# When the kept rows of a decoder's window state are copied: from routing to the projections

## The chip, the core and the metric

The kernel runs on one core of a Trainium2 chip. The metric is device time in microseconds (us) of one execution; the number quoted for a kernel is the median of its runs.

## What is computed

The reference is one layer of a hybrid decoder for a prompt of 1024 tokens and a sample group of eight sequences with four new tokens each. Cut to what matters here:

```
qa, ka, va, qb, kb, vb = project(x, norm1_g, w_in, ...)      # 3072 columns in six segments of 512
o  = [diff_attention(qa, ka, va) ; dilated_window_attention(qb, kb, vb)]
h  = x + W_out o
y  = h + PEER(rms_norm(h))                                   # route to 16 of 16384 experts for each of 8 heads
k_ext = concatenate([state_b_k, kb], axis=1)                 # for the sample group
v_ext = concatenate([state_b_v, vb], axis=1)
return ..., k_ext[:, -2048:], v_ext[:, -2048:]               # the updated window states
```

The last line is what the change is about. Each of the eight sequences has a k and a v state of 2048 rows of 512 numbers (4 MB each, sixteen in all). The updated state is the old one without its first four rows, followed by the four new rows: 2044 rows are kept, 4088 KB of each state, and are copied from one place in device memory to another.

## The kernel before, in words

The program is a sequence of phases with a barrier of all engines after each (`phase` in `build`, L2306): constants, `project`, a small scalar column, `attend_both`, `sample_and_route`, `gates_and_experts`. Nothing of one phase overlaps the next, except transfers that nobody has to wait for.

The constants' phase also copies the 96 padding rows of x, 4 KB each and all contiguous, to the scratch `mix` (L80).

**`project`** (L85) makes the six column segments of the projection for nine tiles of 128 tokens: the loop over segments is outside, that over tiles inside. In a segment of q or k (`QK`, segments 0, 1, 3, 4) a tile goes through PE (24 products), ACT (squares and a copy out of the banks, L375 and L376), DVE (the norm, L305 to L316), PE again (transposes, L256), ACT (a copy of the transposed tile, L384) and then SP, which stores it. Products use three slots by turns, two of them for tiles 0 to 7 and the third for tile 8. The body of ACT for tile n makes the split of tile n's inputs, takes the products of tile n-1, and copies the transposed q or k of tile n-2. Before it writes the transposed tile again, ACT waits until the store of the same slot, two tiles back, has landed:

```
act.wait_ge(qkT_in_psum, nth(c, m, slot) + 1)
since(act, qkT_stored[slot], stores(QK, c, m, slot))
nc.scalar.copy(qkT[slot]..., bank[:, 5 + slot, :]).then_inc(qkT_ready, 1)
```

SP's queue carries, in the order of the program: the weights of two segments ahead (L194, two halves of 1024 KB in rows of 2 KB), for k and v the stores of the tile by token (L210 and L206, 256 KB in 128 rows of 2 KB), and for q and k the store of the transposed tile (L212, 256 KB in 512 rows of 512 bytes). With 16 DMA engines that is 32, 8 and 32 rows for each engine and transfer. POOL's queue carries the nine loads of x (L226), each of which waits for an earlier tile's scaling; then POOL has nothing more to do until attention, where it loads the pages of values (L634).

**`sample_and_route`** (L986) runs over nine tiles n: the output projection, the norm, the routing scores of tile n, and DVE's selection of the 16 best of each head, one tile behind. Eight of the tiles also carry one sequence of the sample group through window attention. SP loads the tile's rows (L1171, L1148, L1174), stores h (L1179) and others. POOL loads the window's values (L1201), stores the small attention output (L1210), and after `h_ready` of tile b calls `move_state` (L977) for k and v of sequence b; the last two sequences' moves wait for the last load of the mixed rows. `move_state` issues two transfers on POOL's queue: the kept rows as 64 rows of 65408 bytes (L982) and the four new rows (L983). At the end POOL waits for all 32 transfers (L1220), and then the phase's barrier follows.

Of the kernel before, what the change touches and what calls it, by code (L numbers as in the profile page):

```python
# [17 lines left out]
D = 1024  # L18
KD = D // P
SEQ = 1024  # L20
DB, DQ = 8, 4
# [5 lines left out]
SEG = 512  # L27
# [15 lines left out]
def since(eng, sem, value):  # L43

    if not isinstance(value, int) or value > 0:
        eng.wait_ge(sem, value)
# [35 lines left out]
            sp.wait_ge(pad_zeroed, 16)  # L82


def project(nc, io, sems, ident, bank):  # L85

# [3 lines left out]
    with ExitStack() as ctx:  # L92
# [129 lines left out]
        @block.gpsimd  # L222
        def _(pool):
            for t in range(TILES):
                since(pool, xs_ready, t - 1)
                pool.dma_start(x_rows[t % 2][:, :], io["x"][t * P:(t + 1) * P, :]).then_inc(x_loaded[t % 2], 16)  # L226

        @block.tensor
        def _(pe):
# [744 lines left out]
LAST = PAIRS - HALFK  # L974


def move_state(pool, io, which, b, moved):  # L977

    state, out, new = (io[name] for name in (("state_k", "win_k_out", "kb"), ("state_v", "win_v_out", "vb"))[which])
    kept = (STATE - DQ) * SEG  # L980
    src, dst = state[b, :, :].rearrange("s c -> (s c)"), out[b, :, :].rearrange("s c -> (s c)")
    pool.dma_start(dst[0:kept].rearrange("(a c) -> a c", a=64), src[DQ * SEG:].rearrange("(a c) -> a c", a=64)).then_inc(moved, 16)  # L982
    pool.dma_start(out[b, STATE - DQ:, :], new[SEQ + b * DQ:SEQ + (b + 1) * DQ, :]).then_inc(moved, 16)  # L983


def sample_and_route(nc, io, sems, ident, bank, weights, chosen, picksT):  # L986

# [1 line left out]
    with ExitStack() as ctx:  # L991
# [3 lines left out]
        def sem(name):  # L995
            return sems(f"{name}_r")
# [100 lines left out]
        state_moved = sem("state_k_moved")  # L1097
# [99 lines left out]
        @block.gpsimd  # L1197
        def _(pool):
            def load_v(b):
                since(pool, values_done, b)  # L1200
                pool.dma_start(vbuf[:, :, :].rearrange("p j c -> p (j c)"), io["win_v"][b, :, :]).then_inc(v_loaded, 16)  # L1201
                pool.dma_start(v_new[:, :], io["vb"][SEQ + b * DQ:SEQ + (b + 1) * DQ, :]).then_inc(v_new_loaded, 16)

            pool.wait_ge(new_loaded, 32)
            load_v(0)
            for b in range(DB):
                if b + 1 < DB:
                    load_v(b + 1)
                pool.wait_ge(o_ready, b + 1)
                pool.dma_start(io["mix"][SEQ + b * DQ:SEQ + (b + 1) * DQ, SEG:D], o[:, :]).then_inc(o_stored, 16)  # L1210
                if b < DB - 2:
                    pool.wait_ge(h_ready, b + 1)
                    move_state(pool, io, 0, b, state_moved)
                    move_state(pool, io, 1, b, state_moved)
            pool.wait_ge(m_loaded, 16 * N)
            for b in range(DB - 2, DB):
                move_state(pool, io, 0, b, state_moved)
                move_state(pool, io, 1, b, state_moved)
            pool.wait_ge(o_stored, 16 * DB)
            pool.wait_ge(state_moved, 64 * DB)  # L1220

        @block.tensor
        def _(pe):
# [1075 lines left out]
def build(nc, io):  # L2299

    with ExitStack() as ctx:
        bank = ctx.enter_context(nc.psum_tensor("banks", [P, 8, 512], F32))
        ident = ctx.enter_context(nc.sbuf_tensor("ident", [P, P], F32))[:, :]
        neg_lam = ctx.enter_context(nc.sbuf_tensor("neg_lambda", [P, 1], F32))[:, :]

        def phase(run, *args):  # L2306
            own = []

            def sems(name):
                own.append(nc.alloc_semaphore(name=name))  # L2310
                return own[-1]

            run(nc, io, sems, *args)

            nc.clear_and_free_semaphores(own)
            nc.all_engine_barrier()

        phase(load_constants, ident)
        phase(project, ident, bank)
        phase(lambda_column, neg_lam)  # L2320
        phase(attend_both, ident, bank, neg_lam)
        chosen = (ctx.enter_context(nc.sbuf_tensor("expert_tok", [P, GT, P], U32)),
                  ctx.enter_context(nc.sbuf_tensor("picks_gate_tok", [P, GT, P], F32)),
                  ctx.enter_context(nc.sbuf_tensor("s_expert", [P, P // PACK], U32)),
                  ctx.enter_context(nc.sbuf_tensor("s_gate", [P, P // PACK], F32)))
        with ExitStack() as held:
            y_tok_space = held.enter_context(nc.sbuf_tensor("y_tok_space", [P, 2 * D], F32))[:, :]
            picksT = y_tok_space[:, 0:3 * ND].rearrange("p (j t) -> p j t", j=3)
            with ExitStack() as early:
                weights = (early.enter_context(nc.sbuf_tensor("w_out_sb", [P, KD, D], F32)),  # L2330
                           early.enter_context(nc.sbuf_tensor("w_q_sb", [P, KD, D], F32)),
                           early.enter_context(nc.sbuf_tensor("sub_keys_sb", [P, PH, 2, P], F32)))
                phase(sample_and_route, ident, bank, weights, chosen, picksT)
            phase(gates_and_experts, bank, chosen, picksT, y_tok_space)


# [124 lines left out]
```

## Time and profile before

| | |
|---|---|
| median of 3 runs | 3398.7 us (3398.31 to 3405.39) |
| the profiled execution, its own time | 3406.61 us |
| span from its first to its last instruction | 3404.9 us |
| PE busy | 3049.2 us, 90% of the span |
| DVE busy | 2648.7 us, 78% |
| ACT busy | 1196.1 us, 35% |
| POOL busy | 1262.9 us, 37% |
| mean DMA rate | 292 GB/s |
| granted TensorE clock, mean | 0.959 |

The span is shorter than the execution's own time by 1.7 us, which lie outside the first and last instruction. Shares of busy time are means over stages with different limits; the stages are looked at one by one below. A granted clock of 1.00 is the level of 2.4 GHz, 0.50 the level of 1.2 GHz.

### The profile page before, as it was taken

The page shows a single profiled execution, that of the slowest core. Times are in us where ns is not written, and L with a number is a line of the kernel's source. Part 1 is how long each engine was busy: PE and PEld are TensorE (multiplying, and loading weights), DVE is VectorE, ACT ScalarE, POOL GpSimd, SP SyncE. Part 2 cuts the span into 40 slices and gives each one's busy share as a digit, 9 for nine tenths or more (in the row PEclk, how much of TensorE's full clock was granted, in tenths as well). Part 3 has the DMA queues.
Part 4 walks back from the last instruction along what each step waited for, and adds up shares of the span by engine and source line. Part 5 has one row for each costly group of instructions (what it writes and reads, how often), then busy time and mean ns, then how long its engine had stood idle before and what let it go on. Part 6 is the DMA issues. An engine that isn't in the chain of part 4 may idle for free. (4 is left out here: it accounts for less than half of the span.)

```text
span 3404.9 us, 56974 instructions
## 1 busy us (share of the span) xinstructions
PE 3049.2 (90%) x20007; PEld 2554.0 (75%) x20007; DVE 2648.7 (78%) x6155; ACT 1196.1 (35%) x2248; POOL 1262.9 (37%) x1184
## 2 busy tenths in 40 slices
PE   6999689898389884774999999999999999999998
PEld 5788445555266653674889898999999998989897
DVE  6545456453069999995899898989898989989898
ACT  5544244554133332995323131322222222313131
POOL 0000123333000000001465656666565656565654
PEclk9999789999699997998999999999999999999999
DMA  4322689998688846379999999999999999999997
GB/s 155 119 70 74 210 315 371 347 349 276 246 293 296 310 158 223 100 198 322 361 346 345 349 344 353 348 350 355 334 354 340 359 350 345 346 347 344 349 350 265
DMA packets 397790, 992.98 MB, mean 292 GB/s; under 512 B 37057, under 2 KB 163906, under 8 KB 394242
## 3 DMA queue, kind: packets, MB, share of 16 engines
q0 software_dynamic: 147040, 595.54, 48.1%
q1 hardware_dynamic: 248178, 383.51, 32.5%
q10 hardware_dynamic: 2368, 11.54, 0.9%
q8 instruction: 88, 1.44, 0.2%
q14 instruction: 116, 0.95, 0.1%
HBM read 911.55 MB, written 146.41 MB: 311 GB/s over the span
## 5 line engine op out<-in xcount | busy, mean ns | idle before, releaser
L2030 PE MATMUL banks<-x_hi,u_hi 128*128 128x320 f32 x2048 | 635.0, 310 | 38.6 <-ACT gelu L2162 29.4
L2030 PE MATMUL banks<-x_hi,u_lo 128*128 128x320 f32 x2048 | 634.7, 310 | 0.0
L2030 PE MATMUL banks<-x_lo,u_hi 128*128 128x320 f32 x2048 | 634.7, 310 | 0.0
L1991 POOL DMA_INDIRECT uv_row<-in_v_rows,expert_tok x384 | 493.3, 1285 | 352.2 <-DVE y_tok_space L2222 244.1
L1991 POOL DMA_INDIRECT uv_row<-in_u_rows,expert_tok x384 | 500.6, 1304 | 319.3 <-DVE dots L2196 219.4
L2222 DVE SCALAR_TENSOR_TENSOR y_tok_space<-uv_row,share,y_tok_space 128x1024 f32<-128x1024 f32 x415 | 532.8, 1284 | 2.9 <-DMA uv_row<-in_v_rows,expert_tok 0.7
L2196 DVE CUSTOM_DVE_ANT_0 uv_row<-uv_row,x_tok 128x1024 f32<-128x1024 f32 x416 | 507.4, 1223 | 0.3 <-issue 0.3
L2047 PE MATMUL banks<-v_hi,coef_hi 128*128 128x512 f32 x1280 | 499.1, 390 | 5.1 <-issue 5.1
L2047 PE MATMUL banks<-v_lo,coef_hi 128*128 128x512 f32 x1280 | 498.9, 390 | 0.0
L2047 PE MATMUL banks<-v_hi,coef_lo 128*128 128x512 f32 x1280 | 498.4, 389 | 0.0
L2030 PEld LDWEIGHTS banks<-x_hi,u_hi 128*128 128x128 f32 x2048 | 386.4, 189 | 40.2 <-issue 29.6
L2105 ACT CAST coef_hi<-gelu 128x640 fp32r<-128x640 f32 x128 | 93.2, 728 | 874.5 <-DVE gelu L2185 874.5
L2030 PEld LDWEIGHTS banks<-x_lo,u_hi 128*128 128x128 f32 x2048 | 386.3, 189 | 1.2
L2030 PEld LDWEIGHTS banks<-x_hi,u_lo 128*128 128x128 f32 x2048 | 386.2, 189 | 0.0
L634 POOL DMA_DIRECT2D values_ps<-in_cache_v x256 | 138.9, 543 | 649.4 <-issue 640.7
L2047 PEld LDWEIGHTS banks<-v_hi,coef_hi 128*128 128x128 f32 x1280 | 240.7, 188 | 54.4 <-issue 5.3
L2047 PEld LDWEIGHTS banks<-v_hi,coef_lo 128*128 128x128 f32 x1280 | 240.7, 188 | 50.3
L2047 PEld LDWEIGHTS banks<-v_lo,coef_hi 128*128 128x128 f32 x1280 | 240.7, 188 | 48.9
L2162 ACT ACTIVATE gelu<-banks 128x320 f32<-128x320 f32 x256 | 112.1, 438 | 419.0 <-PE banks L2030 410.7
L2239 DVE TENSOR_TENSOR y_dense<-y_dense,banks 128x512 f32<-128x512 f32 x192 | 131.9, 687 | 145.5 <-PE banks L2047 143.9
L2061 PE MATMUL banks<-gated_i,onehot_i 128*128 128x128 f32 x1280 | 162.9, 281 | 71.1 <-issue 40.3
L2061 PEld LDWEIGHTS banks<-gated_i,onehot_i 128*128 128x128 f32 x1280 | 150.4, 193 | 83.9 <-issue 83.9
(263 smaller groups left out, 5123.3 us busy)
## 6 DMA issues: line engine op xcount, KB each, us to landing
keys_ps<-in_cache_k SPq DMA_DIRECT2D x256, 256.0 KB, 6.8
values_ps<-in_cache_v POOLq DMA_DIRECT2D x256, 256.0 KB, 6.1
uv_raw<-in_u SPq DMA_DIRECT2D x128, 512.0 KB, 6.8
uv_raw<-in_v SPq DMA_DIRECT2D x128, 512.0 KB, 6.7
scratch_gates<-stage SPq DMA_DIRECT2D x10, 4096.0 KB, 30.1
gates<-scratch_gates SPq DMA_DIRECT2D x128, 320.0 KB, 6.0
out_win_k_out<-in_state_k POOLq DMA_DIRECT2D x8, 4088.0 KB, 14.4
out_win_v_out<-in_state_v POOLq DMA_DIRECT2D x8, 4088.0 KB, 26.7
```

The lines of the kernel that those rows point to most:

```text
L634: pool.dma_start(vbuf[r][:, i, :], io["cache_v"][ds(page, 1), :, :].rearrange("a p c -> (a p) c")).then_inc(v_loaded[r], 16)
L1991: pool.indirect_dma_start(out=rows[n % ROWS][:, :], out_offset=None, in_=io["u_rows" if kind == "u" else "v_rows"], in_offset=bass.Indirec ...
L2030: ins = nc.tensor.matmul(bank[:, c, 0:CH], u[r][a][:, k * P:(k + 1) * P], x2[b][:, k, c * CH:(c + 1) * CH], start=(k == 0 and a == b), sto ...
L2047: ins = nc.tensor.matmul(to, coef[j][a][:, q * P:(q + 1) * P], v[j][b][:, cols], start=(j == 0 and a == b and (first or not held)), stop=( ...
L2061: ins = nc.tensor.matmul(bank[:, 2 * (g % 4) + j // 4, (j % 4) * P:(j % 4 + 1) * P], row1[g % RING][:, j, :], row2[g % RING][:, j, :], sta ...
L2105: nc.scalar.copy(coef[i % BLK][0][:, :], w[i % 2][:, :]).then_inc(coef_hi, 1)
L2162: nc.scalar.activation(w[i % 2][:, c * CH:(c + 1) * CH], bank[:, c, 0:CH], ACT.Gelu).then_inc(gelu_done, 1)
L2196: nc.vector.tensor_tensor_reduce(rows[n % ROWS][:, :], rows[n % ROWS][:, :], x_tok[q % 2][:, :], 1.0, 0.0, ALU.mult, ALU.add, dots[:, grp ...
L2222: nc.vector.scalar_tensor_tensor(out, row, by, out, ALU.mult, ALU.add).then_inc(unit_done, 1)
L2239: nc.vector.tensor_tensor(out, out, bank[:, 2 + n % 2, :], ALU.add).then_inc(y_added, 1)
```

## The change

`move_state` is divided. `keep_state` issues the transfer of the kept rows, now written as 1022 rows of 1024 numbers, and `project` calls it sixteen times on POOL's queue, behind the last load of x. `add_to_state` issues the transfer of the new rows and stays where `move_state` was called. The kept rows have a semaphore of their own that lives from `project` to the end of `sample_and_route`, where POOL waits for it.

```diff
@@ project, gpsimd
             for t in range(TILES):
                 since(pool, xs_ready, t - 1)
                 pool.dma_start(x_rows[t % 2][:, :], io["x"][t * P:(t + 1) * P, :]).then_inc(x_loaded[t % 2], 16)
+            for b in range(DB):
+                for which in range(2):
+                    keep_state(pool, io, which, b, kept_moved)
@@
-def move_state(pool, io, which, b, moved):
+def keep_state(pool, io, which, b, kept_moved):
 
-    state, out, new = (io[name] for name in (("state_k", "win_k_out", "kb"), ("state_v", "win_v_out", "vb"))[which])
+    state, out, _ = state_of(io, which)
     kept = (STATE - DQ) * SEG
     src, dst = state[b, :, :].rearrange("s c -> (s c)"), out[b, :, :].rearrange("s c -> (s c)")
-    pool.dma_start(dst[0:kept].rearrange("(a c) -> a c", a=64), src[DQ * SEG:].rearrange("(a c) -> a c", a=64)).then_inc(moved, 16)
+    pool.dma_start(dst[0:kept].rearrange("(a c) -> a c", c=D), src[DQ * SEG:].rearrange("(a c) -> a c", c=D)).then_inc(kept_moved, 16)
+
+
+def add_to_state(pool, io, which, b, moved):
+
+    _, out, new = state_of(io, which)
     pool.dma_start(out[b, STATE - DQ:, :], new[SEQ + b * DQ:SEQ + (b + 1) * DQ, :]).then_inc(moved, 16)
@@ sample_and_route, gpsimd
                 if b < DB - 2:
                     pool.wait_ge(h_ready, b + 1)
-                    move_state(pool, io, 0, b, state_moved)
-                    move_state(pool, io, 1, b, state_moved)
+                    add_to_state(pool, io, 0, b, state_moved)
+                    add_to_state(pool, io, 1, b, state_moved)
...
-            pool.wait_ge(state_moved, 64 * DB)
+            pool.wait_ge(state_moved, 32 * DB)
+            pool.wait_ge(kept_moved, 32 * DB)
@@ build
         phase(load_constants, ident)
-        phase(project, ident, bank)
+        kept_moved = nc.alloc_semaphore(name="state_rows_kept")
+        phase(project, ident, bank, kept_moved)
...
-                phase(sample_and_route, ident, bank, weights, chosen, picksT)
+                phase(sample_and_route, ident, bank, weights, chosen, picksT, kept_moved, signals=[kept_moved])
```

## Rows read from the trace of the kernel before

In these rows q0 is POOL's queue and q1 is SP's. A packet is what one DMA engine moves in one record; "share of 16 engines" is the time that packets took, as a share of 16 engines over the stretch.

**Rows 1.** By stage: us; busy PE, PEld, DVE, ACT, POOL; clock, DMA share, GB/s.

```profile
100.00:350.00 250.00, 243.28 (x1118) 200.38 (x1119) 126.61 (x158) 110.78 (x172) 0.00 (x0) 1.00 0.27 90
965.00:1297.00 332.00, 292.88 (x2077) 214.13 (x2076) 319.71 (x1681) 106.82 (x261) 19.81 (x39) 0.94 0.70 247
1365.00:3404.90 2039.90, 1943.81 (x11268) 1778.15 (x11268) 1817.09 (x2929) 654.81 (x1155) 1082.29 (x843) 0.99 0.91 328
```

**Rows 2.** DVE's wait for the output projection in routing: total us, times, longest us.

```profile
DVE h_rows_r L1527 <- PE banks L1311: 3.2, 2, 2.2
```

**Rows 3.** The v state copies: issues, and time from issue to landing.

```profile
L982 POOL DMA_DIRECT2D out_win_v_out<-in_state_v x8: 501/506/506, 955.3 to 1300.0; - x8
...
DMA to landing us min/median/max: 25.8/27.5/52.5
```

**Rows 4.** DVE's timeline where routing ends and the experts begin.

```profile
1363.41 0.19 DVE L1682 TENSOR_TENSOR s_gate<-top_exps_r,gate_sum_r 128x32 f32<-128x32 f32 x1
1365.21 0.49 DVE L2247 TENSOR_SCALAR neg_i<-y_tok_space 128x640 f32<-128x640 f32 x1 [1.61 <-PEq L2316]
```

**Rows 5.** PE's longest wait in the projections from 60 us on.

```profile
PE banks L247 <- DVE x_lo L293: 8.6, 8, 1.7
```

**Rows 6.** DMA from 64 to 365 us: SP's queue, and the q/k stores.

```profile
q1 hardware_dynamic: 25776, 24.38, 24.6%
...
scratch_qkT<-qk_T SPq DMA_DIRECT2D x33, 256.0 KB, 2.4
```

**Rows 7.** POOL's timeline between the last load of x and attention.

```profile
63.23 0.53 POOL L226 DMA_DIRECT2D x_rows<-in_x  x1 [6.28 <-DVE x_scaled L280]
403.92 2.31 POOL L634 DMA_DIRECT2D values_ps<-in_cache_v  x4 [340.16 <-issue]
```

**Rows 8.** ACT's timeline in the first column segment: the q/k copies.

```profile
81.48 0.57 ACT L384 COPY qk_T<-banks 128x512 f32<-128x512 f32 x1
...
88.28 0.57 ACT L384 COPY qk_T<-banks 128x512 f32<-128x512 f32 x1
```

**Rows 9.** SP's issues in the same stretch, four merged.

```profile
68.17 21.09 SPq L212 DMA_DIRECT2D scratch_qkT<-qk_T  x4
```

**Rows 10.** DMA from 970 to 979 us, copies beside one SP load: packets by queue.

```profile
q0 software_dynamic: 46, 3.01, 101.1%
q1 hardware_dynamic: 46, 0.09, 3.9%
```

**Rows 11.** SP's stores of h in routing: issues and landing times.

```profile
L1179 SPq DMA_DIRECT2D scratch_h_rows<-h_rows_r x9: 319/443/662, 941.5 to 1323.2; - x9
...
DMA to landing us min/median/max: 4.4/13.2/24.7
```

**Rows 12.** DMA at the start of the kernel: packets by size.

```profile
DMA packets 176, 0.46 MB, mean 100 GB/s; under 512 B 32, under 2 KB 160, under 8 KB 160
...
scratch_mix<-in_x SPq DMA_DIRECT2D x1, 384.0 KB, 3.3
```

**Rows 13.** DMA from 966.9 to 969.9 us, POOL's queue alone: packets by size.

```profile
DMA packets 64, 1.05 MB, mean 352 GB/s; under 512 B 32, under 2 KB 48, under 8 KB 48
```

**Rows 14.** DMA from 638 to 640.4 us: POOL's page loads beside SP's 512-byte rows.

```profile
DMA packets 474, 0.90 MB, mean 376 GB/s; under 512 B 51, under 2 KB 283, under 8 KB 474
...
q0 software_dynamic: 238, 0.77, 87.6%
q1 hardware_dynamic: 236, 0.13, 18.8%
```

**Rows 15.** SP's timeline, second column segment: its first and last k store.

```profile
109.04 0.34 SPq L210 DMA_DIRECT2D out_ka<-h_normed  x1
...
155.52 0.35 SPq L210 DMA_DIRECT2D out_ka<-h_normed  x1
```

**Rows 16.** Granted clock around the restart after the projections, columns as in rows 1.

```profile
395.00:400.00 5.00, 4.33 (x21) 3.92 (x20) 2.40 (x9) 3.23 (x6) 0.00 (x0) 0.50 0.86 297
400.00:405.00 5.00, 4.58 (x30) 1.85 (x31) 3.54 (x14) 1.25 (x5) 1.02 (x2) 0.96 0.16 53
```

More of the change, by code:

```diff
@@ L82, in _, with project @@
             sp.wait_ge(pad_zeroed, 16)
-def project(nc, io, sems, ident, bank):
+def project(nc, io, sems, ident, bank, kept_moved):
     with ExitStack() as ctx:
@@ L974, with state_of, sample_and_route @@
 LAST = PAIRS - HALFK
-def move_state(pool, io, which, b, moved):
-    state, out, new = (io[name] for name in (("state_k", "win_k_out", "kb"), ("state_v", "win_v_out", "vb"))[which])
+def state_of(io, which):
+    return (io[name] for name in (("state_k", "win_k_out", "kb"), ("state_v", "win_v_out", "vb"))[which])
+def keep_state(pool, io, which, b, kept_moved):
+    state, out, _ = state_of(io, which)
     kept = (STATE - DQ) * SEG
     src, dst = state[b, :, :].rearrange("s c -> (s c)"), out[b, :, :].rearrange("s c -> (s c)")
-    pool.dma_start(dst[0:kept].rearrange("(a c) -> a c", a=64), src[DQ * SEG:].rearrange("(a c) -> a c", a=64)).then_inc(moved, 16)
+    pool.dma_start(dst[0:kept].rearrange("(a c) -> a c", c=D), src[DQ * SEG:].rearrange("(a c) -> a c", c=D)).then_inc(kept_moved, 16)
+def add_to_state(pool, io, which, b, moved):
+    _, out, new = state_of(io, which)
     pool.dma_start(out[b, STATE - DQ:, :], new[SEQ + b * DQ:SEQ + (b + 1) * DQ, :]).then_inc(moved, 16)
-def sample_and_route(nc, io, sems, ident, bank, weights, chosen, picksT):
+def sample_and_route(nc, io, sems, ident, bank, weights, chosen, picksT, kept_moved):
     with ExitStack() as ctx:
@@ L1212, in _ @@
                     pool.wait_ge(h_ready, b + 1)
-                    move_state(pool, io, 0, b, state_moved)
-                    move_state(pool, io, 1, b, state_moved)
+                    add_to_state(pool, io, 0, b, state_moved)
+                    add_to_state(pool, io, 1, b, state_moved)
             pool.wait_ge(m_loaded, 16 * N)
             for b in range(DB - 2, DB):
-                move_state(pool, io, 0, b, state_moved)
-                move_state(pool, io, 1, b, state_moved)
+                add_to_state(pool, io, 0, b, state_moved)
+                add_to_state(pool, io, 1, b, state_moved)
             pool.wait_ge(o_stored, 16 * DB)
-            pool.wait_ge(state_moved, 64 * DB)
+            pool.wait_ge(state_moved, 32 * DB)
+            pool.wait_ge(kept_moved, 32 * DB)
         @block.tensor
@@ L2304, in build, with phase @@
         neg_lam = ctx.enter_context(nc.sbuf_tensor("neg_lambda", [P, 1], F32))[:, :]
-        def phase(run, *args):
-            own = []
+        def phase(run, *args, signals=()):
+            own = list(signals)
             def sems(name):
```

## The prediction

> **What bounds the kernel now.** The stages first, because every phase ends at a barrier. In the projections PE is busy for 243.3 of 250 us at the full clock, while the DMA engines are busy for 0.27 of the time and POOL for none; in routing DVE is the limit, 319.7 of 332 us; in the experts PE, with DMA at 0.91 [rows 1]. So the change takes work from a stage that DVE bounds and gives it to one that PE bounds, where the DMA engines look idle. Then I asked whether the copies hold anything up where they are now. DVE's waits in routing have one entry that leads to a transfer: 3.2 us for the output projection, whose second half of the mixed rows comes late behind the copies [rows 2]. At the end the last copy is issued at 1300.0 and the slowest lands after 52.5 us, at 1352.5 [rows 3]; DVE ends its work at 1363.4, and the experts start 1.8 us later [rows 4]. The barrier waits for DVE, not for the copies.
>
> Last I read the projections. From 60 us on PE's longest wait is 8.6 us in all, for DVE's split [rows 5]; no wait for a store appears, as a q/k store lands in 2.4 us and SP's queue takes 24.6% of the DMA engines [rows 6]. That freedom is what the change spends.
>
> **What it removes from routing.** Sixteen issues and 67 MB of copies. I take 3 us of gain, the wait of [rows 2]; the bounds are 0 and 12.3, DVE's whole idle time [rows 1]. POOL saves 8 us of issuing (16 x 0.506 [rows 3]), worth nothing, as its next load there waits for PE. The 16 transfers of new rows stay. The wait for `kept_moved` comes over 700 us after the copies: nothing. If that cover were gone, DVE's end at 1363.4 would still come later than any of it.
>
> **What it adds to the projections.** Sixteen issues of 0.5 us follow the load of x at 63.2; POOL is idle from there to 403.9 [rows 7], so they cost POOL nothing, and nothing queued behind them on POOL is due before that. The copies start when that load has landed, about 68 us.
>
> *How large are the packets?* The source now says rows of 4 KB. But both sides are one contiguous piece of memory, and the trace has two such transfers. The 96 padding rows of 4 KB are moved in 16 packets of over 8 KB (176 less 160, 384 KB in all, so 24 KB each) [rows 12]. The four new rows of 2 KB go, on POOL's queue, in 16 packets of under 2 KB, beside 16 large ones of the copies (1.05 MB over 16: 65408 bytes) [rows 13]. In both the rows of the source are gone and the piece has been cut anew into sixteenths. 4088 KB cut into sixteenths and those into pieces under 64 KB gives 64 pieces of 65408 bytes, just what is there now. I expect the same 65408-byte packets, four for each engine and state, 64 for each engine in all.
>
> *How long do the copies take?* In 9 us with copies on every engine there were 46 packets, 101.1% of 16 x 9 us: 3.16 us each [rows 10]. The slowest store of h, eight packets of 4 KB for each engine, met a copy each time and took 24.7 us: 3.09 [rows 11]. I take 3.1, so 64 x 3.1 = 198 us. Bounds: 2.9, as a full DMA share in the experts would be 328/0.91 = 360 GB/s [rows 1]; and 3.3, from the last state's 16 turns in its 52.5 us [rows 3].
>
> *What do SP's transfers get in that time?* In the same 9 us SP's queue passed 46 packets to the copies' 46 [rows 10]: one for one, whatever their size. With 512-byte rows of SP beside 4 KB packets of POOL it is nearly so: 0.77 MB are 188 of the large, 0.13 MB some 250 of the small [rows 14]. So beside copies a q/k store of 32 rows for each engine takes 32 turns, 32 x 3.1 = 99 us instead of 2.4.
>
> The Trainium skill ("DMA: Bandwidth & Descriptors", Queues, rings and completion order) says that each DMA engine goes round the queues by packets of typically 9 to 17 descriptors. With that a store would need two to four turns; the sum goes by one row for each turn [rows 10, 11].
>
> *What is queued behind.* The q/k store issued at 68.2 [rows 9] lands near 168, the next one, of about 75, near 268; by then the copies' 64 turns are over as well (68 + 198, and 2 us for the 64 small packets). ACT's copy of 81.5 needs the first of these, that of 88.3 the second [rows 8]. ACT works in order, so behind its wait stand the next split, which PE's next products need, and the next copy out of the banks; DVE and PE follow. The copy of 88.3 happens at 268: 180 us late. PE meanwhile finishes the tile that it has begun (5.8 us, from eight tiles in 46.5 us [rows 15]) and needs some 3 us of ACT and DVE to restart, so 177. After the last long idle time the clock stood at 0.50 with PE busy and at 0.96 five us later [rows 16]: bounds 0 and 8, I take 4. I count no further stall for weights: they are asked for two segments ahead, and SP asks for the next after the copies. With the copies gone at 268, the rest of the projections and all later phases run as before, shifted.
>
> **The sum.** 177 + 4 - 3 = +178 us. The profiled execution took 3406.6, which lies 7.9 over the median of 3398.7; I put the sum on the median: **3576 us** (the profiled one would be 3584). Its own range is 3560 to 3605: 64 x 2.9 takes 12 off, 64 x 3.3 adds 13, the clock 4 either way, and I leave 8 to 12 more above for the 7.9 that one execution can differ.
>
> **The rivals.** *The packets are really 4 KB.* For it: the source; against it: [rows 12, 13]. A turn then costs 3.1 x 4096/65408 = 0.19 us. A q/k store takes 32 x 0.22 = 7 us, with SP's own 0.03 (18.8% of 16 x 2.4 us over 236 packets [rows 14]); a row store 8 x 0.3 = 2.4; a segment's weights 64 x 0.3 = 19. The second segment needs 9 x 9.4 + 19 = 104 us of SP's queue instead of 52: +52; the fourth, partly, +10; buffers give 7 back. +55 - 3: 3451, bounds 3420 and 3490.
>
> *An engine takes a dozen of SP's small rows in one turn* beside 65408-byte packets, a case that [rows 10] do not hold, as SP's rows there are of 2 KB. A q/k store is then 3 turns, 9.3 us, a row store one, weights 6: until 266 the kernel makes the rest of the first segment (5 x 9.3 = 46) and the second (9 x 12.4 + 19 = 131), and stands near 165 of the old schedule: +90 with the rest, 3486. That is what the rule of the Trainium skill (same page and section) would give.
>
> *The copies hide, and it is not slower.* SP's work for a tile must stay under PE's 5.8 us beside the copies; a k tile with its two transfers decides. At 4 KB packets that needs about eight small rows for each turn, so 1.5 + 2 us; then the stores land in time and only the 3 us of routing are left: 3396. The one for one of [rows 14] speaks against it. More than 3 us of gain would need DVE's other idle time, which follows PE.
>
> **How the numbers follow.** Chances: 0.62 for the forecast, 0.18 for 4 KB packets, 0.10 for a dozen rows a turn, 0.10 for hidden copies. The range 3440 to 3605 holds the forecast's own range (0.59), the dozen (0.10) and the upper part of the 4 KB case (0.11). 0.2% is 6.8 us, about what a measurement of this kernel can tell from no change. Slower by more: the first three, 0.90; within it 0.07, faster 0.03, from the last.
>
> **What would show it.** Right: the kept copies landing up to some 200 us after issue; as many packets over 8 KB as before; a q/k store with a landing near 100 us; PE all but idle from about 92 to 270 with DMA full; projections ending some 178 us later; routing about 3 us shorter. Wrong: some 15000 more packets, all under 8 KB, and stalls of ten to fifty us in the second and fourth segment instead (the packets were 4 KB); stores of 9 us beside 65408-byte packets (several rows a turn); PE unbroken through the projections (hidden).

## The result, and the profile after

The changed kernel takes 3590.6 us (median of 4 runs, 3587.1 to 3594.9) against 3401.6 us before on the same terms; the ratio is 1.0554, with a 95% interval of 1.0541 to 1.0567. The profiled executions took 3587.1 and 3406.6 us, +180.5. The forecast was 3576, +178.

First the stages: the windows of the changed kernel, in the columns of [rows 1].

```profile
90.00:178.00 88.00, 8.92 (x28) 6.95 (x28) 3.41 (x5) 2.81 (x5) 0.00 (x0) 0.54 1.01 332
178.00:265.00 87.00, 8.73 (x28) 6.78 (x28) 3.41 (x5) 2.80 (x5) 0.00 (x0) 0.54 1.00 330
265.00:275.00 10.00, 0.00 (x0) 0.00 (x0) 0.00 (x0) 1.42 (x2) 0.00 (x0) 0.50 0.47 163
275.00:280.00 5.00, 0.52 (x1) 0.50 (x2) 4.00 (x3) 2.89 (x4) 0.00 (x0) 0.50 0.18 52
280.00:285.00 5.00, 5.00 (x15) 3.87 (x14) 3.95 (x6) 3.52 (x4) 0.00 (x0) 0.59 0.18 52
285.00:290.00 5.00, 5.00 (x26) 4.12 (x25) 2.06 (x4) 1.73 (x4) 0.00 (x0) 1.00 0.00 0
290.00:545.00 255.00, 245.42 (x1127) 201.98 (x1125) 120.77 (x150) 108.13 (x169) 0.00 (x0) 1.00 0.27 90
```

From 90 to 265 us the DMA engines are full, PE has 18 us of work, and its granted clock is 0.54 on the mean and 0.50 from 265 to 280; after 290 the projections run as before, at the full clock and a DMA share of 0.27. What held PE is read from ACT's timeline, the copies of the transposed q and k:

```profile
159.42 0.59 ACT L387 COPY qk_T<-banks 128x512 f32<-128x512 f32 x1 [77.96 <-DMA scratch_qkT<-qk_T]
...
245.13 0.59 ACT L387 COPY qk_T<-banks 128x512 f32<-128x512 f32 x1 [81.99 <-DMA scratch_qkT<-qk_T]
...
273.58 0.59 ACT L387 COPY qk_T<-banks 128x512 f32<-128x512 f32 x1 [24.73 <-DMA scratch_qkT<-qk_T]
...
280.26 0.57 ACT L387 COPY qk_T<-banks 128x512 f32<-128x512 f32 x1
```

In the kernel before, the copies of these tiles went at 81.5 and 88.3 [rows 8] and the next at 94.7. Each now waits for a store of the same slot: 78.0, 82.0 and 24.7 us. The copy that comes third is 178.9 us late, and behind it the waits for transfers are gone.

Who held the stores is in the DMA view from 110 to 150 us (q0 is POOL's queue, q1 SP's):

```profile
DMA packets 484, 12.81 MB, mean 320 GB/s; under 512 B 48, under 2 KB 290, under 8 KB 290
...
q0 software_dynamic: 242, 12.69, 96.9%
q1 hardware_dynamic: 242, 0.12, 1.0%
```

Of 484 packets, 290 are under 8 KB, so 194 are large: 12.69 MB over 194 are 65.4 KB each, 96.9% of 16 x 40 us over 194 is 3.20 us. The other 48 of POOL's 242 are under 512 bytes: the signals that end a transfer, 16 for each. SP's queue passed 242. In the trace's records of this stretch each of the 48 is 4 bytes long, and 240 of POOL's 242 packets start 21 to 27 ns after the start of a row of SP's. So the queues alternate packet by packet and not in runs of several, and the small signals count as turns.

The copies' landing (issue to landing, line L990) and the packets of the whole execution:

```profile
L990 POOL DMA_DIRECT2D out_win_v_out<-in_state_v x8: 498/498/502, 64.3 to 71.3; - x8
...
DMA to landing us min/median/max: 15.9/111.4/201.7
```

The last of them is issued at 71.3, and 201.7 us later it is 273.0: where the third wait of ACT ends. The page counts

```profile
DMA packets 397791, 992.98 MB, mean 277 GB/s; under 512 B 37058, under 2 KB 163907, under 8 KB 394243
```

that is, one packet more than the page of the kernel before (397790; under 8 KB 394242): the rows written as 4 KB are still 65408-byte packets, 64 for each state.

Last the end of routing, DVE's timeline, to be set beside [rows 4], and its wait of [rows 2] in the same stretch 182 us later:

```profile
1544.09 0.19 DVE L1696 TENSOR_TENSOR s_gate<-top_exps_r,gate_sum_r 128x32 f32<-128x32 f32 x1
1545.91 0.49 DVE L2261 TENSOR_SCALAR neg_i<-y_tok_space 128x640 f32<-128x640 f32 x1 [1.63 <-PEq L2330]
```

```profile
DVE h_rows_r L1541 <- PE banks L1325: 2.2, 1, 2.2
```

Routing ends 180.7 us later than before, the experts start 180.7 later and the span ends 180.5 later. POOL's first page load in attention was already 181.1 us behind [rows 7]:

```profile
585.01 2.32 POOL L637 DMA_DIRECT2D values_ps<-in_cache_v  x4 [513.17 <-issue]
```

So the whole loss arises in the projections, and routing gives nothing back that a run could tell: the wait for the late mixed rows is 2.2 us instead of 3.2.

### The profile page after: what moved, and what is told of

Read it like the earlier page. It is cut to its first block and busy times, and to the rows that moved or that the text cites. A ratio compares the mean times of both kernels' runs of the same rounds, so it can differ in the third digit from the quotient of the medians.

```text
span 3585.4 us, 56974 instructions
## 1 busy us (share of the span) xinstructions
PE 3054.7 (85%) x20007; PEld 2559.3 (71%) x20007; DVE 2647.7 (74%) x6155; ACT 1195.8 (33%) x2248; POOL 1261.0 (35%) x1184
## 5 line engine op out<-in xcount | busy, mean ns | idle before, releaser
L250 PE MATMUL banks<-w_hi,x_hi 128*128 128x512 f32 x432 | 176.2, 408 | 187.5 <-DVE x_lo L296 186.4
L250 PEld LDWEIGHTS banks<-w_hi,x_hi 128*128 128x128 f32 x432 | 83.6, 193 | 207.1 <-DVE x_lo L296 188.4
```

The source lines that it names most:

```text
L250: ins = nc.tensor.matmul(bank[:, slot, :], x[slot][a][:, k, :], w[c % 2][b][:, k // KH, k % KH, :], start=(k == 0 and a == b), stop=(k == ...
```

## The experiments

The theory: each DMA engine takes a packet from POOL's queue and one from SP's in turn, so that a store's time is its rows for each engine times the time of a packet of the copies; PE is held until the copies are over. The rivals: the 67 MB cost time by themselves, through bandwidth; or the stores wait until what was queued ahead of them is done; and, for what the change could have brought, that routing is slowed by the copies as a whole. Medians, with the kernel before run on the same chip:

| kernel | us | before | ratio, 95% interval |
|---|---|---|---|
| pieces of at most 4096 bytes | 3746.9 | 3403.5 | 1.1012 (1.0995 to 1.1029) |
| pieces of at most 16 KB | 3577.8 | 3403.5 | 1.0520 (1.0502 to 1.0538) |
| only the k states in the projections | 3487.3 | 3403.5 | 1.0242 (1.0227 to 1.0258) |
| no kept rows copied | 3403.0 | 3403.5 | 1.0000 (0.9991 to 1.0009) |
| true rows of 4096 bytes | 3479.0 | 3402.7 | 1.0221 (1.0205 to 1.0236) |
| true rows of 8192 bytes | 3531.4 | 3402.7 | 1.0375 (1.0359 to 1.0391) |
| sixteen copies paced, 65408 bytes | 3482.6 | 3402.7 | 1.0238 (1.0224 to 1.0252) |
| sixteen copies paced, 4096 bytes | 3483.2 | 3402.7 | 1.0230 (1.0216 to 1.0244) |
| eight copies apart, 4096 bytes | 3421.9 | 3402.2 | 1.0059 (1.0044 to 1.0074) |
| eight copies apart, 65408 bytes | 3427.5 | 3402.2 | 1.0075 (1.0061 to 1.0089) |
| stores on two queues | 3579.8 | 3403.7 | 1.0510 (1.0493 to 1.0528) |
| rows of 8176 bytes | 3622.2 | 3403.7 | 1.0647 (1.0629 to 1.0665) |

### What leaving routing is worth

```diff
-            for b in range(DB):
-                for which in range(2):
-                    keep_state(pool, io, which, b, kept_moved)
...
-            pool.wait_ge(kept_moved, 32 * DB)
```

> The kept rows are not copied at all (that part of the output is left out); the new rows are. It shows the whole that the place of the copies can be worth. By my theory the copies in routing cost 3 us (the wait for the late mixed rows): 3396 to 3399, at most 12 us under the kernel before. By the rival that the copies slow routing through memory as a whole, 20 us or more under it. The projections are as before, 361 us.

Without any of the copies the kernel takes the same time as before within 0.1%. The wait of [rows 2] shrinks to 1.0 us in the window 963 to 1295, and the median does not see it:

```profile
DVE h_rows_r L1537 <- PE banks L1321: 1.0, 1, 1.0
```

The expected 3396 to 3399 was missed. The kernel before hides the copies completely, and no place for them can gain more than some 3 us (0.09% of 3403, the bound of the interval). My 3 us was the upper end of what can be there, not the middle.

### Half of the copies

```diff
             for b in range(DB):
-                for which in range(2):
-                    keep_state(pool, io, which, b, kept_moved)
+                keep_state(pool, io, 0, b, kept_moved)
...
+                    keep_state(pool, io, 1, b, kept_moved)
                     add_to_state(pool, io, 1, b, state_moved)
```

> Only the eight k states are copied in the projections, in packets of 65408 bytes; the v states stay in routing as before. By my theory the stall ends when the copies end, so it loses 32 of its 64 packets on each engine, 32 x 3.15 = 101 us: about 80 us over the kernel before, 3480 (3470 to 3490). The first store still takes about 90 us, the second lands with the end of the copies. If the stall were a cost of each store, whatever the copies behind it, one wait of 78 us and a second of about the same would remain, and the time would be 3560 or more.

Measured 3487, +84. ACT's timeline:

```profile
161.66 0.59 ACT L386 COPY qk_T<-banks 128x512 f32<-128x512 f32 x1 [79.08 <-DMA scratch_qkT<-qk_T]
...
173.17 0.59 ACT L386 COPY qk_T<-banks 128x512 f32<-128x512 f32 x1 [7.79 <-DMA scratch_qkT<-qk_T]
```

The first wait is 79.1 us, as with all sixteen; the second ends with the copies after 7.8, and there is no third. The end of the copies sets the loss, not a price for each store.

### The size of a packet

Two runs cut the contiguous piece smaller; two more made each state two transfers, its even and its odd rows, so that no side is contiguous:

```diff
-    pool.dma_start(..., src[DQ * SEG:].rearrange("(a c) -> a c", c=D)).then_inc(kept_moved, 16)
+    pool.dma_start(..., src[DQ * SEG:].rearrange("(a c) -> a c", c=D), max_dma_last_dim=4096).then_inc(kept_moved, 16)
```
```diff
+    row = 1024
+    rows_to, rows_from = dst[0:kept].rearrange("(a c) -> a c", c=row), src[DQ * SEG:].rearrange("(a c) -> a c", c=row)
+    for odd in range(2):
+        pool.dma_start(rows_to[odd::2, :], rows_from[odd::2, :]).then_inc(kept_moved, 16)
```

(16384 in place of 4096 for the second, row = 2048 for rows of 8192 bytes.)

> The changed kernel with each copy cut into packets of at most 4096 bytes; nothing else differs. By my theory (an engine passes a packet of the copies and then about one row of SP's, so a store's time goes with the size of the copies' packets) a q/k store takes 7 us beside the copies instead of some 90, no wait of ACT is above 10 us, and the time is 3451 us, between 3420 and 3490. By the first rival (the 67 MB themselves take the engines' time, and SP gets a share by bytes) nothing changes: 3580 to 3595, with waits of about 80 us. By the second (SP's stores are served only when the copies in front of them are over) the same 3580 to 3595.

> The same with packets of at most 16 KB (16352 bytes). By my theory a q/k store takes 22 to 26 us beside the copies, seven to nine tiles are made in the 200 us of the copies instead of two, and the time lies between those of 4 KB and of 64 KB, at 3540 to 3565. By both rivals 3580 to 3595.

> Each state is copied by two transfers, its even and its odd rows of 4096 bytes, so that a side is no longer one contiguous piece and the packets are true rows of 4 KB that start at multiples of 4096 bytes. With pieces of at most 4096 bytes cut from the whole, the packets were of 8176 bytes, took 0.72 us on the mean, and the copies lasted over 400 us. If it was the odd length (8176 bytes, no multiple of 64) that made them slow, rows of 4096 bytes take about 0.2 us beside SP's, a q/k store 7 us, and the time is the 3451 us of my prediction's rival (3420 to 3490). If each packet between two places of device memory has a cost of its own whatever its alignment, a 4 KB packet takes 0.36 us or more, the copies at least 16 x 1022 x 0.36 / 16 = 368 us, and the time is that with 8176 bytes, 3747, or longer.

> The same with rows of 8192 bytes, 511 of each state in two transfers: as long as the packets of 8176 bytes within 0.2%, but at multiples of 8192 bytes. If the odd length was the cause: packets near 8192/65408 x 3.15 = 0.39 us, a q/k store 14 us, copies over in 200 to 230 us, 3470 to 3540 us. If size alone: 0.72 us, copies of over 400 us, near 3747 (3700 to 3790).

Read in order of size. The DMA view from 90 to 120 us, with pieces of 16 KB, rows of 8 KB and rows of 4 KB:

```profile
q0 software_dynamic: 631, 9.70, 91.6%
q1 hardware_dynamic: 635, 0.31, 3.5%
```

```profile
q0 software_dynamic: 1253, 9.59, 92.8%
q1 hardware_dynamic: 1253, 0.63, 6.9%
```

```profile
q0 software_dynamic: 1996, 7.90, 90.1%
q1 hardware_dynamic: 1937, 0.96, 13.8%
```

One for one at each size (631 to 635, 1253 to 1253, 1996 to 1937). The pace of the tiles follows: ACT's copies with 16 KB, and with rows of 8 KB:

```profile
102.78 0.58 ACT L387 COPY qk_T<-banks 128x512 f32<-128x512 f32 x1 [20.61 <-DMA scratch_qkT<-qk_T]
...
129.59 0.58 ACT L387 COPY qk_T<-banks 128x512 f32<-128x512 f32 x1 [23.09 <-DMA scratch_qkT<-qk_T]
```

```profile
87.08 0.59 ACT L387 COPY qk_T<-banks 128x512 f32<-128x512 f32 x1 [5.49 <-DMA scratch_qkT<-qk_T]
...
99.44 0.59 ACT L387 COPY qk_T<-banks 128x512 f32<-128x512 f32 x1 [8.64 <-DMA scratch_qkT<-qk_T]
```

A q/k tile takes 86 us beside packets of 64 KB (159.4 to 245.1), 27 beside 16 KB, 12 beside 8 KB; beside rows of 4 KB it is 9.0 (83.8 to 92.8). Both rivals said that size changes nothing; as the cause of the long store they fall. What the amount of the copies costs by itself is seen below, where they are paced. With rows of 8 KB and of 4 KB the times of 3531 and 3479 are inside the ranges that the theory gave, and a packet of 4 KB took 0.22 us (90.1% of 16 x 30 us over 1996), not the 0.36 of the rival. The total falls less than the store, 3591, 3578, 3531, 3479: the copies last 205 to 250 us at each size, and k tiles and weights now come into that time. With rows of 8 KB, DVE waited 110.7 us in all for stores of ka and ACT 78.6 for those of q and k. With 16 KB I gave 3540 to 3565 and missed: a wait of 67.6 us for the store of ka, queued behind 2 MB of weights, was not in my estimate.

With the limit of 4096 bytes the result went the other way: 3747. The page shows 404958 packets and 402434 under 8 KB, 8191 more of these than with the change; that is 512 for each state, so 4088 KB / 512 = 8176 bytes each, and not 4096. They were slow, and POOL's queue ran full:

```profile
q0 software_dynamic: 608, 4.84, 97.7%
q1 hardware_dynamic: 540, 0.26, 4.4%
```

```profile
472.60 0.76 POOL L990 DMA_DIRECT2D out_win_v_out<-in_state_v  x1 [397.61 <-issue]
```

97.7% of 16 x 30 us over 608 packets is 0.77 us, against 0.36 with rows of 8192 bytes (92.8% over 1253), the few signals counted in. The sixteenth copy could be issued only after 397.6 us. To see whether the odd length does that, the rows were given 8176 bytes (row = 2044):

> As with rows of 8192 bytes (3531 us, 0.37 us a packet), even and odd rows by two transfers, but the rows have 8176 bytes, 512 of each state, so that they start at odd multiples of 16 bytes. With the limit of 4096 bytes the trace had packets of 8176 bytes as well, which took 0.72 us, and the time was 3747. If the odd starts made those slow, these take 0.7 us too and the time is near 3747 (3690 to 3800). If what was slow there is that such a packet is two pieces of 4088 bytes, these run like the rows of 8192: 3531 (3515 to 3550).

3622 lies between both, and both expectations miss (3690 to 3800, 3515 to 3550). From 90 to 120 us:

```profile
q0 software_dynamic: 928, 7.07, 83.0%
q1 hardware_dynamic: 922, 0.46, 21.4%
```

83.0% of 480 us over 928 packets is 0.43 us, and SP's 922 packets take 21.4% where 1253 took 6.9%. Rows of 8176 bytes are slower than rows of 8192 and slow SP's rows too; the rest, from 0.43 to 0.77, stays open. That a recorded packet there is two pieces of 4088 bytes would fit POOL's stop: with rows of 4096 bytes, 64 for each engine and state, POOL's queue filled as well (one issue waited 217.1 us), with 32 rows of 8192 or 8176 bytes it did not. It is argued, not shown.

### Two queues for the stores

```diff
-   sp.dma_start(io["qkT"][at:at + 4, :, r].rearrange("b p t -> p b t"), qkT[slot][:, :, :]).then_inc(qkT_stored[slot], 16)
+   sp.dma_start(io["qkT"][at:at + 2, :, r].rearrange("b p t -> p b t"), qkT[slot][:, 0:2, :]).then_inc(qkT_stored[slot], 16)
...
+   act.wait_ge(qkT_ready, nth(c, m, slot) + 1)
+   act.dma_start(io["qkT"][at:at + 2, :, ds(tile(m, slot) * P, P)].rearrange("b p t -> p b t"), qkT[slot][:, 2:4, :]).then_inc(qkT_stored[slot], 16)
```

> The changed kernel, but each q/k store is divided: SP stores its first half (16 rows for each DMA engine), ACT the second half on its own queue. In the changed kernel POOL's queue passed 242 packets between 110 and 150 us, 48 of them of 4 bytes, and SP's queue 242. If an engine takes a packet from every queue in turn, the two halves run side by side, 17 turns of 40/(242/16) = 2.6 us each: a store takes about 45 us instead of 86, two more tiles are made while the copies last, and the time falls by about 12 us, to 3578 (3568 to 3586). If the engine only gives the copies every second turn, whatever the number of other queues, a store still takes about 86 us and the time stays at 3590 (3586 to 3596).

The DMA view from 110 to 150 us; q10 is ACT's queue:

```profile
q0 software_dynamic: 253, 13.41, 101.2%
q1 hardware_dynamic: 253, 0.12, 1.0%
q10 hardware_dynamic: 253, 0.12, 1.0%
```

```profile
121.84 0.59 ACT L387 COPY qk_T<-banks 128x512 f32<-128x512 f32 x1 [40.00 <-DMA scratch_qkT<-qk_T]
...
167.19 0.59 ACT L387 COPY qk_T<-banks 128x512 f32<-128x512 f32 x1 [40.93 <-DMA scratch_qkT<-qk_T]
...
216.54 0.59 ACT L387 COPY qk_T<-banks 128x512 f32<-128x512 f32 x1 [44.99 <-DMA scratch_qkT<-qk_T]
```

253, 253 and 253: a packet from each queue in turn. A tile takes 45 and 49 us instead of 86, and the time is 3580, as expected. This is the clearest evidence for the mechanism: the same copies, the same bytes, and the store is about twice as fast because it stands in two queues.

### Pacing the copies

```diff
             for b in range(DB):
                 for which in range(2):
+                    pool.wait_ge(made, 8 + (b * 2 + which) * 13 // 5)
                     keep_state(pool, io, which, b, kept_moved)
```

> The changed kernel with its 65408-byte packets, but POOL waits before each of the sixteen copies for a product of the projections (the 8th, then about every 2.6th, so one copy in 15 us). By my theory a copy holds an engine for four turns, 12.6 us, in which a q/k store passes five rows of its 32 and then goes through at once: no wait of ACT is above 10 us, since the same slot is written again after 11.6 us. 3405 us (3400 to 3430), as the kernel before or a little slower. If 67 MB in the projections cost time by themselves (memory, weights that come late), the time is 3440 or more.

> The same pacing with true rows of 4096 bytes. If such rows move at the rate of the large packets, a q/k store beside them takes 7 us and nothing waits: 3402 us (3397 to 3408), the same as the kernel before. If a 4 KB packet takes 0.36 us or more, a state takes 23 us where the next one is due in 15, the copies run together and last some 370 us, and the time is 3480 or more.

3483 for both, where I had 3405 and 3402: a miss, and the same one at both sizes. For the first the rival's condition (3440 or more) came true: sixteen copies in the projections cost some 80 us in both forms, and as true rows of 4096 bytes without pacing too (3479), which points at their amount. The large packets, issued back to back, make the rest of the loss, from there to 3591. The waits for transfers in the projections, with 65408 bytes (us in all, times, longest):

```profile
DVE h_normed L317 <- DMA out_ka<-h_normed: 24.6, 2, 22.3
...
ACT h_rows L380 <- DMA out_va<-h_rows: 23.9, 1, 23.9
...
DVE h_normed L317 <- DMA out_kb<-h_normed: 17.8, 2, 9.8
...
ACT h_rows L380 <- DMA out_vb<-h_rows: 9.1, 1, 9.1
ACT qk_T L388 <- DMA scratch_qkT<-qk_T: 8.8, 3, 6.1
```

The q/k stores are nearly free (8.8 us), but the k and v stores by token are not. The wait of 22.3 us ends at 151.5; the queues ahead of it:

```profile
118.32 1.16 SPq L194 DMA_DIRECT2D w_raw<-in_w_in  x2
122.19 0.36 SPq L210 DMA_DIRECT2D out_ka<-h_normed  x1
```

```profile
119.58 0.50 POOL L991 DMA_DIRECT2D out_win_k_out<-in_state_k  x1 [19.95 <-PE banks L251]
132.96 0.50 POOL L991 DMA_DIRECT2D out_win_v_out<-in_state_v  x1 [12.89 <-PE banks L251]
```

SP's stores of ka stand behind 2 MB of weights, which have to pass one row at a time beside two copies that run into each other: the second is issued 13.4 us after the first, and a copy takes 15.3 at least in this run. A count, as an estimate, says why there is little room: 64 x 3.2 = 205 us of copies are to go into the 281 us from 80 to 361, in which the kernel before already uses 0.26 of the DMA engines, 73 us. That fills 278 of 281. So the projections have just about the time for the copies beside their own weights and stores, and none to spare. That this is the cause is argued from the count, not shown.

Then half of them, placed clear of each other and of the weights (the v states stay in routing):

```diff
+            for b, after in enumerate((15, 18, 24, 27, 33, 36, 40, 44)):
+                pool.wait_ge(made, after)
                 keep_state(pool, io, 0, b, kept_moved)
```

> Only the eight k states are copied in the projections, as true rows of 4096 bytes, each behind a product chosen so that it meets neither another copy nor the loads of weights (products 15, 18, 24, 27, 33, 36, 40, 44); the v states stay in routing. With all sixteen paced, PE's long waits stood where two copies and the 2 MB of weights came together on the DMA engines. If that is the cause, PE now waits for no transfer for more than 2 us and the time is that of the kernel before: 3403 us (3398 to 3409). If 33 MB in the projections cost time by their amount, it is half of what sixteen paced copies cost, +40: 3443, and 3425 at least.

> The same eight copies at the same products in packets of 65408 bytes. A copy holds each DMA engine for four turns, 12.6 us, in which a store gets five rows on; a slot is written again 11.6 us later. If the packet's size matters only through that, each of the eight copies costs PE 0 to 5 us: 3403 to 3430, likeliest 3410. If large packets starve the stores however few there are, a stall of 20 us or more for each: over 3500.

3422 and 3428. The second is inside its range; the first is between what I expected (3403) and the rival (3425 at least), and fits neither. The first's waits for transfers:

```profile
ACT qk_T L387 <- DMA scratch_qkT<-qk_T: 10.1, 3, 4.3
...
DVE h_normed L316 <- DMA out_ka<-h_normed: 8.7, 2, 5.3
DVE h_normed L316 <- DMA out_kb<-h_normed: 8.3, 2, 5.1
ACT h_rows L379 <- DMA out_va<-h_rows: 7.0, 1, 7.0
...
ACT h_rows L379 <- DMA out_vb<-h_rows: 4.5, 1, 4.5
```

The waits of over 20 us are gone, but the longest for each kind of store are still 4 to 7 us (in the second run 8.2 to 9.5 for ka, va and kb). That the two slots of a tile cannot take this up, so that part of it reaches PE, fits the loss of 20 us; it was not tested by a third slot. No version tried beats the kernel before, and by the run without copies no place for them could by more than 0.1%.

## The prediction against its own steps

- *The packets stay at 65408 bytes.* Right: one packet more in 397790. It was decided from two small transfers [rows 12, 13].
- *The copies' length.* 64 x 3.1 = 198 us was forecast, to end at 268 with the signals; it was 3.2 us a packet and 273.0.
- *One row for each turn.* Right in the ratio, 242 to 242 and 253 to 253 to 253. The Trainium skill ("DMA: Bandwidth & Descriptors", Queues, rings and completion order) says that an engine goes round the queues by packets, typically of 9 to 17 descriptors; no run here agrees: wherever both queues had work their packets stand about one for one, whether POOL's had 65408 bytes or 4096, in the records of the changed kernel one by one, and the measurement decides.
- *A store's time.* 99 us was forecast, 86 measured (159.4 to 245.1; the first store, of the tile copied at 67.5, took some 91). The term was mis-sized because I took every turn of POOL's for a large packet; 48 of 242 are signals, so the mean turn is 16 x 40 / 242 = 2.6 us, and 33 turns (32 rows and SP's own signal) make 87.
- *Two waits.* Wrong in the detail: the second ended at 245 and not at 268, and a third of 24.7 us followed to 273.6. The end of the copies sets the loss in the forecast and in the run, as the run with half of them shows. That the sum was hardly touched is also luck: the copies ended 5 us later than forecast, but what waited for their end was the copy of 94.7 and not that of 88.3, 6.4 us later in the kernel before; 268 - 88.3 and 273.6 - 94.7 are both about 179.
- *Restart and clock.* PE's first products after the wait stand in a stretch with the clock at 0.50, and it is back at 1.00 from 285. From ACT's copy (178.9 us late) to POOL's first page load in attention (181.1) it adds 2.2, where I had -3 and +4; of the later phases 0.6 comes back. My 4 us was read too narrowly: before the five us of [rows 16] the clock had gone up to 0.83 from 385 to 390 and down again.
- *Routing.* The step that failed, though small: -3 us was forecast and nothing can be told from 0 (a ratio of 1.0000 without the copies). The wait of [rows 2] was put at its full length, but DVE's shorter wait did not shorten the execution by anything that a run could tell: the copies were hidden there already.
- *The sum.* +178 forecast, +180.5 between the profiled executions. The medians differ by 189 (by the interval, 184 to 193); the other 8.5 us are that the profiled execution of before lies 5.0 above its median and that of after 3.5 below.
- *The rivals.* True 4 KB packets gave 3479, inside the 3420 to 3490 that the rival had, 28 over its middle. Hidden copies: not even eight of sixteen, placed by hand, were free.

## What to carry to other kernels

A low mean share of the DMA engines is not room for a bulk copy: on these engines a small store beside it gets one row for each packet of the copy, so multiply its rows for each engine by the time of the copy's packet, and ask who waits for that store. Then add the copy's whole DMA time to what the stage already uses and compare it with the stage's length; and before moving a transfer, take it out altogether once, which shows the most that any place can give (here nothing that a run could tell). How long packets are is read from the trace, not from the rows in the source: a contiguous piece is cut anew.

## What the runs showed of the hardware that was not expected

- The signals at a transfer's end take turns like data: 48 of POOL's 242 packets between 110 and 150 us.
- With rows of 8176 bytes a packet took 0.43 us and the kernel 3622, with rows of 8192 bytes 0.36 us and 3531; in packets of 8176 bytes that came of a limit of 4096 it was 0.77 us and 3747.
- POOL's queue has an end: in the run with the limit of 4096 bytes fifteen copies were issued without a stop, and the sixteenth waited 397.6 us.
